# Prompt mLSTM in chunks of 128 tokens with a running state, two heads a step

**Profiler page.** The page is one execution under the profiler, slowest core; times in us unless marked ns, Lnnn a source line. Parts: engine busy times, 40 slices in busy tenths (PEclk is TensorE's granted clock), DMA queues, the critical chain, the costliest instruction groups (busy, mean ns, idle before and its releaser), DMA issues.

```text
span 3726.3 us, 49285 instructions
## 1 busy us (share of the span) xinstructions
PE 3300.5 (89%) x20029; PEld 2946.7 (79%) x20029; DVE 1271.3 (34%) x1871; ACT 1027.7 (28%) x1670; POOL 323.8 (9%) x299
## 2 busy tenths in 40 slices
PE   4998898588999999999878968989578999999998
PEld 3997334277999999999767856777267999999998
DVE  3211222615333232234103167777015333232232
ACT  4212322024322111113043256666004322111110
POOL 0000000200010010010000033444000010010010
PEclk7998788788999999999878969989658999999999
DMA  3110000320111111111221000000302111111113
GB/s 142 46 42 15 0 0 1 108 79 30 45 43 48 46 45 46 49 45 42 80 91 53 24 1 1 2 1 1 109 27 74 45 44 47 46 45 46 49 45 116
DMA packets 63508, 169.48 MB, mean 45 GB/s; under 512 B 7318, under 2 KB 28419, under 8 KB 62099
## 3 DMA queue, kind: packets, MB, share of 16 engines
q1 hardware_dynamic: 60060, 157.69, 13.4%
q10 hardware_dynamic: 3288, 9.56, 0.7%
HBM read 153.42 MB, written 17.99 MB: 46 GB/s over the span
## 4 chain that ended last, share of the span: by engine, by line
PE 77%; DVE 7%; ACT 4%; issue 3%; SPq 3%; DVEq 2%; DMA 2%; ACTq 0%; POOLq 0%; POOL 0%
PE ps L351 56%; PE ps L836 2%; PE ps L673 2%; PE ps L2212 1%; PE ps L802 1%; PE ps L2509 1%; SPq L2458 1%; PE ps L2169 1%; PE ps L804 1%; PE ps L1704 1%; PE ps L2156 1%; SPq L2457 1%; PE ps L517 1%; PE ps L2158 1%; PE ps L1296 1%
## 5 line engine op out<-in xcount | busy, mean ns | idle before, releaser
L351 PE MATMUL ps<-h_hi,w_hi 128*128 128x344 f32 (+1 forms) x3424 | 743.8, 324 | 68.9 <-DVE w_lo L307 22.4
L351 PE MATMUL ps<-h_lo,w_hi 128*128 128x344 f32 (+1 forms) x3424 | 739.2, 322 | 0.0
L351 PE MATMUL ps<-h_hi,w_lo 128*128 128x344 f32 (+1 forms) x3424 | 734.0, 321 | 0.0
L351 PEld LDWEIGHTS ps<-h_hi,w_hi 128*128 128x128 f32 x3424 | 585.3, 191 | 74.7 <-issue 62.9
L351 PEld LDWEIGHTS ps<-h_lo,w_hi 128*128 128x128 f32 x3424 | 588.7, 191 | 0.0
L351 PEld LDWEIGHTS ps<-h_hi,w_lo 128*128 128x128 f32 x3424 | 579.1, 190 | 0.0
L307 DVE TENSOR_TENSOR w_lo<-w_raw,w_hi 128x1024 fp32r<-128x1024 f32 (+1 forms) x202 | 303.2, 1502 | 323.5 <-ACT w_hi L301 323.5
L301 ACT ACTIVATE w_hi<-w_raw 128x1024 fp32r<-128x1024 f32 (+1 forms) x202 | 208.7, 1034 | 472.2 <-PE ps L351 455.4
L1496 POOL TENSOR_TENSOR f_silu<-f_silu,nb_r 128x1032 f32<-128x1032 f32 x44 | 107.1, 2435 | 1852.3 <-ACT f_silu L1460 1852.3
L1418 DVE TENSOR_TENSOR xT<-xT,ps 128x1032 f32 (+1 forms) x64 | 78.7, 1229 | 449.1 <-PE ps L351 449.1
L351 PE MATMUL ps<-hid_hi,w_hi 128*128 128x344 f32 x1056 | 224.0, 320 | 0.0
(11 more groups left out here) (481 smaller groups left out, 3885.6 us busy)
## 6 DMA issues: line engine op xcount, KB each, us to landing
w_raw<-w_gu SPq DMA_DIRECT2D x88, 512.0 KB, 3.6
w_raw<-w_dn SPq DMA_DIRECT2D x32, 448.0 KB, 3.2
w_raw<-w_a SPq DMA_DIRECT2D x27, 512.0 KB, 3.5
w_raw<-w_o SPq DMA_DIRECT2D x16, 512.0 KB, 3.7
w_raw<-w_dn SPq DMA_DIRECT2D x16, 512.0 KB, 3.6
pages<-cmp SPq DMA_DIRECT2D x64, 128.0 KB, 2.5
both<-slc SPq DMA_DIRECT2D x64, 128.0 KB, 2.4
w_raw<-w_b SPq DMA_DIRECT2D x9, 512.0 KB, 3.7
```

What stands on the lines that cost most here:

```text
L351: mm = pe.matmul(ps[:, 3 * slot + c, 0:cut], w[:, slot, k * P:(k + 1) * P], a[:, k, c * cut:(c + 1) * cut], start=(k == 0 and w is w_hi an ...
```

**Starting point.**

| what | us |
|---|---|
| time, median of 3 runs | 3724.62 |
| lowest and highest of them | 3722.95 and 3727.48 |
| time of the profiled execution | 3728.12 |
| its span | 3726.3 |
| PE busy in the span | 3300.5 (89%) |
| DVE busy | 1271.3 (34%) |
| ACT busy | 1027.7 (28%) |
| POOL busy | 323.8 (9%) |

**Computes.**

```
        log_d = jnp.where(causal, bcum[..., :, None] - bcum[..., None, :] + ig[..., None, :], -jnp.inf)
        log_inter = bcum + m[..., None]
        m_t = jnp.maximum(jnp.max(log_d, axis=-1), log_inter)
        w_intra = jnp.exp(log_d - m_t[..., None])
        w_inter = jnp.exp(log_inter - m_t)
        sc = jnp.einsum('bthd,bshd->bhts', qc, kc) * w_intra
        num = jnp.einsum('bhts,bshd->bhtd', sc, vc) + w_inter[..., None] * jnp.einsum('bthd,bhde->bhte', qc, c)
        den = jnp.sum(sc, axis=-1) + w_inter * jnp.einsum('bthd,bhd->bht', qc, n)
        hh = num / jnp.maximum(jnp.abs(den), jnp.exp(-m_t))[..., None]
        ...
        c_new = decay[..., None, None] * c + jnp.einsum('bhs,bshd,bshe->bhde', w_s, kc, vc)
        n_new = decay[..., None] * n + jnp.einsum('bhs,bshd->bhd', w_s, kc)
```

**Change tried.** The quadratic form and the separate state stage go; the mLSTM of the prompt now runs in 16 steps, a step being one chunk of 128 tokens and one pair `j` of heads (`chunk(p)`: chunk p // 2, pair p % 2). The state of all four heads stays in SBUF (`Cb`: the 128 wide features, `Cs`: the other 64, for the two heads of a pair in the upper and lower half), and is an output after the last step.

- Gates: `R0`, `R2` and `R1` are all turned into columns (24 small transposes for 8), `R2` at the chunks' ends is spread over the partitions (4 small matmuls for 1), and DVE clears the state and forms the exponents of three sets of weights (`wgd`), which ACT raises in one Exp. ACT's copies of PSUM are 2 for 2.
- A step on PE: `lines` (spread a row of `R2` for two heads), `scores` (4 matmuls of 128 columns), `turn_k` (3 transposes of keys), `outputs` (from the second chunk on 4 matmuls of 193 columns with the old state, then 2 with this chunk's scores), `update` (4 of 193), `turn_out` (3 transposes of results, four steps later).
- On DVE: `args` (mask), `weighted` (scores times weights), `keys` (weighted keys), `numer` (sum of the two numerators), `states` (four scale-and-adds), `variance` once a chunk, `normed_rows`.
- On ACT: `exps`, `inter` (the old state's part, scaled), `squares` (sums of squares over the free axis), `roots` once a chunk (Ln and Exp, each with a table load), `turned` (results to `mix` with the gain).
- On POOL, which had nothing here: two copies a step that put the 64-feature halves of the queries into `qm`, whose other half is zero, so that all score matmuls use 128 rows.
- `con` shrinks from 2068 to 1296 columns. The state's output is written by three transfers for two. Fences 3 and 4 stand next to each other. The other edits are renamed semaphores (`c2_ld` becomes a count of `con_in`, `kv_e` goes).

The core of the diff; the lines that go are in the functions printed above:

```diff
...
+            dve.sem_inc(gr_d, 1)
+            dve.memset(wgd[:, 1:3, 0, :], 0.0)
+            dve.wait_ge(gr_a, 3)
+            dve.memset(Cs[:, :, :], 0.0)
+            dve.memset(Cb[:, :, :], 0.0)
+            dve.tensor_tensor(wgd[:, 0, :, :], cols[:, 0, :, :], nMe[:, :, :], ALU.add)
+            dve.tensor_tensor(wgd[:, 1, 1:, :], cols[:, 1, 1:, :], nMe[:, 0:NT - 1, :], ALU.subtract)
...
+            def lines(p):
+                c, j, t = chunk(p)
+                if p >= 1:
+                    pe.wait_ge(k_a, p)
+                for r in range(2):
+                    mm = pe.matmul(ps[:, 0, r * P:(r + 1) * P], C("head_rows", 4, (2 * j + r) * P, P), R2[0:4, t], start=True, stop=True)
+                mm.then_inc(k_n, 1)
+
+            def scores(p):
+                c, j, t = chunk(p)
+                pe.wait_ge(k_q, p + 1)
+                if p >= 1:
+                    pe.wait_ge(k_p, p)
+                for r in range(2):
+                    o = ps[:, 1, r * P:(r + 1) * P]
+                    pe.matmul(o, kT[:, wide(j, r), t], mix[:, wide(j, r), t], start=True, stop=False)
+                    mm = pe.matmul(o, kT[:, 3 * j + 1, t], qm[:, p % 2, r, :], start=False, stop=True)
+                mm.then_inc(k_s, 1)
+
+            def turn_k(p):
+                c, j, t = chunk(p)
+                if p >= 1:
+                    pe.wait_ge(k_w, p)
+                for q in range(3):
+                    mm = pe.transpose(ps[:, 2, q * P:(q + 1) * P], kT[:, 3 * j + q, t], C("ident"))
+                mm.then_inc(k_t, 1)
+
+            def outputs(p):
+                c, j, t = chunk(p)
+                if p >= 1:
+                    pe.wait_ge(k_m, p)
+                if c:
+                    pe.wait_ge(k_c, p - 1)
+                    for r in range(2):
+                        o = ps[:, 4, r * W:(r + 1) * W]
+                        pe.matmul(o, mix[:, wide(j, r), t], Cb[:, 2 * j + r, :], start=True, stop=False)
+                        mm = pe.matmul(o, mix[:, 3 * j + 1, t], Cs[:, 2 * j + r, :], start=False, stop=True)
+                    mm.then_inc(k_v, 1)
+                pe.wait_ge(k_p, p + 1)
+                for r in range(2):
+                    mm = pe.matmul(ps[:, 3, r * W:(r + 1) * W], pw[:, p % 2, r, :], v_ext[:, c, 2 * j + r, :], start=True, stop=True)
+                mm.then_inc(k_v, 1)
+
+            def update(p):
+                c, j, t = chunk(p)
+                pe.wait_ge(k_w, p + 1)
+                if p >= 1:
+                    pe.wait_ge(k_c, p)
+                for r in range(2):
+                    pe.matmul(ps[:, 5, r * W:(r + 1) * W], kw[:, p % 2, 2 * r * P:2 * r * P + P], v_ext[:, c, 2 * j + r, :],
+                              start=True, stop=True)
+                for r in range(2):
+                    mm = pe.matmul(ps[:, 6, r * W:(r + 1) * W], kw[:, p % 2, P:2 * P], v_ext[:, c, 2 * j + r, :], start=True, stop=True)
+                mm.then_inc(k_u, 1)
+
+            def turn_out(p):
+                pe.wait_ge(k_z, p + 1)
+                if p >= 1:
+                    pe.wait_ge(k_o, p)
+                for q in range(3):
+                    mm = pe.transpose(ps[:, 7, q * P:(q + 1) * P], tokT[:, p % 2, q, :], C("ident"))
+                mm.then_inc(k_b, 1)
+
+            lines(0)
+            scores(0)
+            turn_k(0)
+            lines(1)
+            for p in range(STEPS + 4):
+                if p < STEPS:
+                    outputs(p)
+                if p + 1 < STEPS:
+                    scores(p + 1)
+                    turn_k(p + 1)
+                if p < STEPS:
+                    update(p)
+                if p + 2 < STEPS:
+                    lines(p + 2)
+                if p >= 4:
+                    turn_out(p - 4)
 
...
+            def exps(p):
+                act.wait_ge(k_a, p + 1)
+                act.activation(pw[:, p % 2, :, :], pw[:, p % 2, :, :], ACT.Exp).then_inc(k_x, 1)
+
+            def inter(p):
+                c, j, t = chunk(p)
+                act.wait_ge(k_v, out_n(p) - 1)
+                if p >= 4:
+                    act.wait_ge(k_z, p - 3)
+                for r in range(2):
+                    ins = act.activation(num[:, p % 4, r, :], ps[:, 4, r * W:(r + 1) * W], ACT.Identity,
+                                         scale=wgd[:, 1, c, 2 * j + r:2 * j + r + 1])
+                ins.then_inc(k_i, 1)
+
+            def squares(p):
+                c, j, t = chunk(p)
+                act.wait_ge(k_m, p + 1)
                 act.drain()
...
+                for r in range(2):
+                    ins = act.activation((junk_a, junk_b)[r][:, :], num[:, p % 4, r, 0:DH], ACT.Square,
+                                         accum_out=ssq[:, c % 2, 2 * j + r:2 * j + r + 1])
+                ins.then_inc(k_sq, 1)
+
+            def roots(c):
+                act.wait_ge(k_r, c + 1)
+                act.activation(rr[:, c % 2, :], rr[:, c % 2, :], ACT.Ln)
+                act.drain()
+                act.activation(rr[:, c % 2, :], rr[:, c % 2, :], ACT.Exp, scale=-0.5).then_inc(k_rr, 1)
+
+            def turned(p):
+                c, j, t = chunk(p)
+                act.wait_ge(k_b, p + 1)
+                act.activation(mix[:, 3 * j, t], ps[:, 7, 0:P], ACT.Identity, scale=G("g_hb", 0))
+                act.activation(mix[:, 3 * j + 1, t], ps[:, 7, P:2 * P], ACT.Identity, scale=G("g_hm", 0))
+                act.activation(mix[:, 3 * j + 2, t], ps[:, 7, 2 * P:3 * P], ACT.Identity, scale=G("g_hb", 1)).then_inc(k_o, 1)
+
...
+            exps(0)
+            for p in range(STEPS + 4):
+                if p + 1 < STEPS:
+                    exps(p + 1)
+                if 2 <= p < STEPS:
+                    inter(p)
+                if p < STEPS:
+                    squares(p)
+                if p >= 2 and p % 2 == 0 and p <= STEPS:
+                    roots(p // 2 - 1)
+                if p >= 4:
+                    turned(p - 4)
+
...
+        def mlstm_pool(pool):
+            pool.wait_ge(fence_s, 3 * 2)
+            pool.memset(qm[:, :, :, :], 0.0)
+            pool.drain()
+            for p in range(STEPS):
+                c, j, t = chunk(p)
+                if p >= 2:
+                    pool.wait_ge(k_s, p - 1)
+                for r in range(2):
+                    rows = slice(64 * r, 64 * r + 64)
+                    pool.tensor_copy(qm[rows, p % 2, r, :], mix[rows, 3 * j + 1, t])
+                    pool.drain()
+                pool.sem_inc(k_q, 1)
+
+        def mlstm_dve(dve):
+            def args(p):
+                c, j, t = chunk(p)
+                dve.wait_ge(k_n, p + 1)
+                for r in range(2):
+                    h = 2 * j + r
+                    ins = dve.scalar_tensor_tensor(out=pw[:, p % 2, r, :], in0=ps[:, 0, r * P:(r + 1) * P],
+                                                   scalar=cols[:, 0, c, h:h + 1], in1=C("causal"), op0=ALU.add, op1=ALU.min)
+                ins.then_inc(k_a, 1)
+
+            def weighted(p):
+                dve.wait_ge(k_x, p + 1)
+                dve.wait_ge(k_s, p + 1)
+                dve.tensor_tensor(pw[:, p % 2, :, :], pw[:, p % 2, :, :], ps[:, 1, 0:2 * P].rearrange("p (r t) -> p r t", r=2),
+                                  ALU.mult).then_inc(k_p, 1)
+
+            def keys(p):
+                c, j, t = chunk(p)
+                dve.wait_ge(k_t, p + 1)
+                if p >= 2:
+                    dve.wait_ge(k_u, p - 1)
+                dve.tensor_tensor(kw[:, p % 2, :].rearrange("p (r d) -> p r d", r=2), ps[:, 2, 0:2 * DH].rearrange("p (r d) -> p r d", r=2),
+                                  wgd[:, 0, c, 2 * j:2 * j + 2].unsqueeze(2).to_broadcast([P, 2, DH]), ALU.mult).then_inc(k_w, 1)
+
+            def numer(p):
+                c, j, t = chunk(p)
+                dve.wait_ge(k_v, out_n(p))
+                pv = ps[:, 3, 0:2 * W].rearrange("p (r w) -> p r w", r=2)
+                if c:
+                    dve.wait_ge(k_i, p - 1)
+                    dve.tensor_tensor(num[:, p % 4, :, :], num[:, p % 4, :, :], pv, ALU.add)
                 else:
...
+                    dve.tensor_copy(num[:, p % 4, :, :], pv)
+                dve.drain()
+                dve.sem_inc(k_m, 1)
+                dve.tensor_tensor(dd[:, c % 2, 2 * j:2 * j + 2], num[:, p % 4, :, DH], num[:, p % 4, :, DH], ALU.mult)
+
+            def states(p):
+                c, j, t = chunk(p)
+                dve.wait_ge(k_u, p + 1)
+                for r in range(2):
+                    h, rows = 2 * j + r, slice(64 * r, 64 * r + 64)
+                    dve.scalar_tensor_tensor(out=Cb[:, h, :], in0=Cb[:, h, :], scalar=wgd[:, 2, c, h:h + 1],
+                                             in1=ps[:, 5, r * W:(r + 1) * W], op0=ALU.mult, op1=ALU.add)
+                    ins = dve.scalar_tensor_tensor(out=Cs[rows, h, :], in0=Cs[rows, h, :], scalar=wgd[rows, 2, c, h:h + 1],
```

(33 more changed lines are left out.)

281 lines of the change are left out of this document (66 added, 215 removed).

**Estimate beforehand.** PE was taken as the bound of both old stages. Start 6.8, loop 101, end 10 and handover 6 made 123.8 us for 305.1; with 1.5 for `con`, 3545.3, less 3.5 against the median, 3542 us; range 3516 to 3595.

**Effect.** The kernel now needs 4.9% less time.

| | before | after |
|---|---|---|
| median of 4 runs, us | 3724.3 | 3541.89 |
| lowest and highest | 3722.95 and 3727.48 | 3539.03 and 3545.74 |
| profiled execution, and its span | 3728.12, 3726.3 | 3539.03, 3536.9 |

The ratio is 0.951, with an interval of 0.9493 to 0.9526. The forecast was 3542. As will be seen, a part of this agreement is errors that cancel.

What follows compares the result with a forecast made beforehand.

Steps and rivals of the forecast that it cites:

- end: After the last update: state updates, variance, roots, then rows, transposes and `turned` for the last two steps: 10 us.
- handover: From the first output transfer to the samples' first matmul, with a third transfer: 6 us.
- `con`: start of the gates: Constants load 772 fewer columns ahead of all other loads: 1.5 us less, between nothing and 1.8.
- behind the stretch: After the piece from the gates' first instruction to the samples' first matmul (the stretch): only names change, 0 us.
- 5.8 us a step: PE's time for one loop step at full clock, the middle of 5.1 and 6.3 us.
- The slow start, +8: The loop's first step and a half cost double, as PE comes from an idle stretch: 8 us, between 0 and 17.
- Waits, +3: Waits in the loop add 3 us in all.
- The order buys 1.1 us a step: In the loop, scores and turned keys ahead of `update` cover DVE's `keys`; without that 1.1 us a step, 18 us, 3560.
- the first rival: DVE and ACT set the loop's step: 8.0 us a step, 32 us more, 3574 us; chance 0.15.
- Stationary loads: Rival: changes of operand on PE show in the loop, 2.5 us a step, 40 us, 3582 us; chance 0.06.
- The low clock: Rival: PE stays at the low clock, 11.5 us a step, loop 179 us for 101, 3620 us; chance 0.10.
- in series: Rival: at each `outputs` PE waits for everything of the step before, 21.4 us a step, 3783 us; chance 0.03.

Runs made afterwards that it cites:

- run 3: The changed kernel with DVE's variance moved from behind the state update to the head of the step: median 3530.0 us, ratio 0.9472, loop 86.50 us.
- run 7: run 3's kernel with the state's transfers issued ahead of the last four results and the last turned results alternating between two PSUM banks: end and handover 10.7 us for 15.9.
- run 5: run 3's kernel with the state's update put ahead of the next step's scores and turned keys: loop 88.06 us for 86.50.
- run 6: run 3's kernel with two unread DVE maxima over PSUM added a step, ahead of the scale-and-adds: loop grew by 4.5 us.
- run 8: run 7's kernel with `lines` for all four heads once a chunk in place of two heads once a step: gates to samples' first matmul 123.5 us, 0.9 less.
- run 10: run 3's kernel with one of a step's four score matmuls using 64 rows in place of 128: loop 5.3 us longer.
- run 4: The changed kernel with 772 more columns of constants loaded, which nobody reads: first weight matmul at 14.20 us for 14.31, gates at 344.1 for 343.7.

**Why the prediction was right.**

| term, us | forecast | measured |
|---|---|---|
| start: PE's gates, and on to the first L849 | 2 + 4.8 | 1.65 + 5.85 |
| loop | 101 | 97.2 |
| end | 10 | 13.6 |
| handover | 6 | 3.6 |
| sum in place of 305.1 | 123.8 | 121.8 |
| `con`: start of the gates | -1.5 | +0.4 |
| behind the stretch | 0 | -6.5 |

- **PE's work sets the time: right in the main, but with no margin.** The gain is that PE's busy time fell from 262 us (226 + 36) to 90 in the loop; a part of this is the clock, 0.81 and 0.82 before and 0.95 after. In the changed kernel the wait for the roots sets the longer steps as well (6.2 to 9.8 us), and with that wait gone DVE and ACT together are a little slower than PE, as is told behind these points.
- **5.8 us a step: too high.** Steps without waits are 5.33 us apart before results are turned (L814 at 381.02 and 386.35) and 5.61 with them (412.19 and 417.80). The sum of the records, 6.3, counts each drain. The lower bound from the slope (time per column), 5.1, was nearer for the matmuls; `lines`, 0.64 for 0.42, was the largest single miss in it. With a step of 4.02 in place of the slow first one, run 3's loop is 84.2 us for the forecast's 90.
- **The slow start, +8: too high.** The first step took 5.85 us at 0.67, the second, with the same work on PE, 4.02 at 1.00: 1.8.
- **Waits, +3: too low.** Waits and what the clock lost by them were 11.2 us, by run 3 from the second step on. The prediction named the place (ACT's roots ahead of `turned` and `inter`, 6.2 us against 5.8) and let it go with "the step beside it has only 3.3". What it missed is in no duration: the roots wait for DVE's variance, which stands behind the state's update and the masks in DVE's row, and in the step beside, `inter` waits for DVE. It added up ACT's row and didn't ask what ACT's instructions there wait for.
- These three errors, -5.8, -6.2 and +8.2, leave -3.8. The end (+3.6; the last three rounds of turning, 1.94 us each, through one bank, run 7) and the handover (-2.4) nearly cancel too. The agreement of the total to a microsecond is luck. The agreement of the mechanism, with the limits named here, isn't.
- **The order buys 1.1 us a step: wrong.** Undone it cost 1.6 us in all (run 5). The keys are ready 1.1 us behind the numerators, and PE's own `outputs`, 2.0 us, lie in between in either order. The prediction counted the scores as the only cover.
- **Rivals.** That DVE and ACT set the step was the first rival. In the changed kernel it came true in part: behind the roots they do, at a third of its price (11.2 us of 32). In run 3's kernel they are nearly level with PE: 0.70 us more on DVE costs 0.28 a step (run 6), and 1.4 us less on PE in the loop gain nothing (run 8). Stationary loads don't show: with 128 rows throughout the scores start 0.22 us apart. This disagrees with the sentence of the Trainium skill ("TensorE: Matmul & The Clock Gate", Part 3, "The mechanism") by which a load overlaps only where the row group differs. The same section also has loads into a background weight buffer pulled ahead of matmuls in flight, and with that the trace agrees. What the 0.39 us of a matmul with other rows are (run 10) stays open. The low clock didn't stay: 0.95 over the loop. Nothing ran in series.
- **`con`: wrong**, as run 4 showed. That the first matmul moved by 0.5 us the other way and the gates began 0.4 later isn't shown to be the change's doing: in the kernels of the experiments the gates began between 344.0 and 345.9 us.

The margin between PE and the chain of DVE and ACT is read best in run 3, where PE no longer waits. A chunk, that is two steps, takes PE 11.22 us there, but the numerators come only every 11.52. ACT's `squares` start as soon as the numerators are there, and so show their pace:

```profile
397.27 0.36 ACT L909 ACTIVATE junk_a<-num 128x192 f32<-128x192 f32 x1 [0.77 <-DVEq L993]
...
403.62 0.36 ACT L909 ACTIVATE junk_a<-num 128x192 f32<-128x192 f32 x1 [0.78 <-DVEq L993]
...
408.79 0.36 ACT L909 ACTIVATE junk_a<-num 128x192 f32<-128x192 f32 x1 [0.77 <-DVEq L993]
```

In the step with the roots ACT's row up to `inter`, and then DVE's `numer`, fill 6.35 us. In the other step DVE's row is full up to `normed_rows`, `inter` waits for that (L900 for L1023), and 5.17 us pass. PE doesn't feel it, because it comes out of the first chunks with a lead, by which the numerators are there before PE needs them: 1.96 us at 399.23, 0.76 at 444.12, none at the end. This one account fits four runs. In run 6 the numerators come every 12.14 us a chunk, and the lead is gone by the middle of the loop. In run 8 PE is faster and meets the chain earlier (its first wait is at 412.62). In run 5 the keys, which come behind the numerators, would take a part of the lead. In run 10 PE's chunk, 12.00, is the longer of the two, and PE doesn't wait in the loop. An estimate from these numbers: in a longer prompt the chain would set the pace, at 11.5 us a chunk.

Of what would have been seen, PE busy above nine tenths (0.93), the clock and the samples' first matmul 183 us earlier were right. Two signs weren't: the steps weren't equal (5.33 and 5.61 us without waits, 6.2 to 9.8 with the roots), and PE waited ahead of L844 in 6 of 16 steps, which was the first rival's sign for each step.
